# First pair of FFN 1 as float32 products of raw operands, row factor applied behind

**Profile.** How to read it: one execution, slowest core, us unless ns; L and a number is a source line. 1 busy time by engine, 2 the same in 40 slices (tenths; PEclk the granted TensorE clock), 3 DMA queues, 4 the chain that set the end, 5 groups by cost and what they waited for, 6 DMA issues and landing times.

```text
span 533.5 us, 8948 instructions
## 1 busy us (share of the span) xinstructions
PE 524.2 (98%) x3085; PEld 456.2 (86%) x3085; DVE 451.9 (85%) x717; ACT 375.6 (70%) x639; POOL 60.6 (11%) x102
## 2 busy tenths in 40 slices
PE   8999999999999999999999999999999999999995
PEld 6998888888889879998888788899888888888894
DVE  6898999999999884877788756779899999999975
ACT  6866677667677574767997864676577776776754
POOL 1002000000000300442532102000000000000015
PEclk9999999999999999999999999999999999999999
DMA  9877656587565546567635254427655676555602
GB/s 266 313 237 246 181 177 213 177 255 236 177 215 179 178 115 208 161 214 250 238 118 199 79 165 152 158 80 238 215 186 169 218 236 218 173 167 168 219 2 79
DMA packets 69965, 99.68 MB, mean 187 GB/s; under 512 B 1941, under 2 KB 55393, under 8 KB 69938
## 3 DMA queue, kind: packets, MB, share of 16 engines
q1 hardware_dynamic: 68336, 94.48, 54.7%
q0 software_dynamic: 1456, 4.59, 2.6%
q10 hardware_dynamic: 146, 0.27, 0.1%
HBM read 98.27 MB, written 1.06 MB: 186 GB/s over the span
## 4 chain that ended last, share of the span: by engine, by line
PE 87%; ACT 5%; DMA 3%; DVE 2%; issue 1%; SPq 1%; POOL 0%; POOLq 0%; ACTq 0%; DVEq 0%
PE bank L2093 22%; PE bank L2119 15%; PE bank L1946 12%; PE bank L2096 11%; PE bank L1948 11%; PE bank L1947 11%; DMA raw<-in_w_in 2%; ACT decay L1110 1%; ACT w_hi L724 1%; PE bank L2199 1%; DMA x<-in_x 1%; SPq L448 1%; ACT xbc L1128 1%; PE bank L2388 1%; DVE w_lo L1286 0%
## 5 line engine op out<-in xcount | busy, mean ns | idle before, releaser
L1286 DVE TENSOR_TENSOR w_lo<-raw,w_hi 128x1024 fp32r<-128x1024 f32 x126 | 153.8, 1224 | 30.6 <-ACT w_hi L724 30.2
L724 ACT ACTIVATE w_hi<-raw 128x1024 fp32r<-128x1024 f32 x126 | 130.5, 1052 | 14.3 <-PE bank L1948 10.2
L2093 PE MATMUL bank<-hT_both,w_hi 128*128 128x512 f32 x512 | 127.7, 391 | 0.1
L2093 PEld LDWEIGHTS bank<-hT_both,w_hi 128*128 128x128 f32 x512 | 93.8, 188 | 22.5 <-issue 3.1
L2096 PEld LDWEIGHTS bank<-hT_both,w_lo 128*128 128x128 f32 x512 | 69.8, 190 | 5.1
L2096 PE MATMUL bank<-hT_both,w_lo 128*128 128x256 f32 x512 | 71.4, 282 | 0.0
L909 ACT ACTIVATE conv_acc<-bank 128x512 f32<-128x512 f32 x64 | 38.4, 599 | 42.4 <-PE bank L2096 42.4
L1946 PE MATMUL bank<-w_hi,hT_both 128*128 128x512 f32 (+1 forms) x176 | 66.0, 375 | 1.3 <-DVE hT_both L1381 0.9
L1946 PE MATMUL bank<-hT_both,w_hi 128*128 128x256 f32 x224 | 63.8, 285 | 0.0
L1948 PE MATMUL bank<-w_hi,hT_both 128*128 128x512 f32 (+1 forms) x176 | 63.6, 361 | 0.0
L1947 PE MATMUL bank<-w_lo,hT_both 128*128 128x512 f32 (+1 forms) x176 | 63.5, 361 | 0.0
(11 more groups left out here) (308 smaller groups left out, 962.1 us busy)
## 6 DMA issues: line engine op xcount, KB each, us to landing
raw<-in_ffn_w SPq DMA_DIRECT2D x54, 1024.0 KB, 5.4
raw<-in_w_in SPq DMA_DIRECT2D x16, 1024.0 KB, 5.6
kv_tok<-in_ffn_w SPq DMA_DIRECT2D x10, 1024.0 KB, 6.0
raw<-in_w_out SPq DMA_DIRECT2D x6, 1024.0 KB, 4.9
x<-in_x SPq DMA_DIRECT2D x4, 256.0 KB, 3.9
kv_tok<-in_ffn_w SPq DMA_DIRECT2D x4, 256.0 KB, 5.0
z_silu<-in_ffn_w SPq DMA_DIRECT2D x4, 256.0 KB, 5.4
norm_w<-cs_heads POOLq DMA_DIRECT2D x2, 512.0 KB, 6.0
```

The lines of the kernel that those rows point to most:

```text
L724: act.activation(by_tile(dst) if columns else dst, src, ACT.Copy).then_inc(hi_ready, 1)
L1286: dve.tensor_tensor(lo, src, hi, ALU.subtract).then_inc(half_ready, 1)
L2093: pe.matmul(bank[:, GU_BANK, :], w_cols(slot, k)[0], hT_both[:, k, :, :].rearrange("p j l -> p (j l)"), start=k == 0, stop=k == KD - 1, sk ...
```

**Timings so far.**

- time, median of 3 runs: 535.55 us (535.39 to 535.9)
- span of the profiled execution: 533.5 us
- TensorE matmul (PE): 524.2 us busy, 98%
- VectorE (DVE): 451.9 us, 85%
- ScalarE (ACT): 375.6 us, 70%
- GpSimd (POOL): 60.6 us, 11%
- moved by DMA: 99.68 MB, mean 187 GB/s, 69965 packets
- idle time of PE in the first 42 us: 2.9 us
- idle time of PE in the last 13.5 us: 5.8 us

**Reference program.**

```python
def rms_norm(x, w):
    y = xf * lax.rsqrt(jnp.mean(xf * xf, axis=-1, keepdims=True) + EPS)
    return (y * w.astype(jnp.float32)).astype(x.dtype)

def swiglu(h, w1, w3, w2):
    return (jax.nn.silu(h @ w1) * (h @ w3)) @ w2
...
        h = rms_norm(x, ffn1_norm[l])
        x = x + FFN_RESIDUAL_WEIGHT * swiglu(h, ffn1_w1[l], ffn1_w3[l], ffn1_w2[l])
        h = rms_norm(x, mix_norm[l])
        proj = h @ w_in[l]      # then attention heads and SSD heads, joined and sent through w_out
...
        x = x + FFN_RESIDUAL_WEIGHT * swiglu(h, ffn2_w1[l], ffn2_w3[l], ffn2_w2[l])
    return rms_norm(x, final_norm)
```

**Patch.**

- x comes a second time, transposed on the host (`xT`, features on partitions), with the norm weight as 8 columns in front; the row-major x is loaded later in FFN 1, for the residual.
- The first pair's gate and up products are float32 products of xT times the norm weight with raw weights; the row factor is applied behind them (the scale of the silu, and a second factor in the multiplication).
- The sum of squares is taken from the columns: squares on ScalarE, three additions on VectorE, a product with ones on TensorE that leaves the mean in every partition, and a power on GpSimd over 128 elements of each partition. With this row VectorE forms h in columns, which is split for all later pairs, without transposes.
- The sums of w2 for pair 0 come behind both products of the pair on VectorE; the load of this w2 comes behind those of the gate and up weights of pair 1.
- All weights are packed on the host so that each partition of a 1 MB transfer reads 8 KB in one piece; the first pair's weights come in eight transfers of 256 KB with 2 KB for each partition.

```diff
+def by_pairs(w):
+    return w.reshape(KD, P, FI, 2 * P).transpose(2, 1, 0, 3).reshape(FI * P, 2 * HALF)
+def by_row_pairs(w):
+    return w.reshape(-1, 2, P, D).transpose(0, 2, 1, 3).reshape(-1, 2 * D)
+def by_first_rows(w1, w3):
+    both = np.stack([w1[:, 0:2 * P], w3[:, 0:2 * P]]).reshape(2, KD // 2, 2, P, 2, P)
+    return both.transpose(4, 1, 3, 0, 2, 5).reshape(-1, 4 * P)
+def by_columns_of_x(x, norm):
+    xT = x.reshape(TT, P, KD, P).transpose(3, 0, 2, 1).reshape(P, TT * D)
+    return np.concatenate([norm.reshape(KD, P).T, xT], axis=1)
...
         def ffn_load(eng, n, i, kind):
...
-            src = (w1s, w3s)[kind][n].rearrange("(k p) f -> p k f", p=P)[:, :, bass.ts(i, 2 * P)]
-            eng.dma_start(dst.rearrange("p (k f) -> p k f", k=KD), src).then_inc(raw_loaded[s], 16)
+            eng.dma_start(dst, (w1s, w3s)[kind][n][bass.ts(i, P), :]).then_inc(raw_loaded[s], 16)
...
# SyncE
-            load_x(0, 0)
-            load_x(0, 1)
+            for odd in range(2):
+                for b in range(4):
+                    load_rows(odd, b)
+            for j in (3, 4):
+                xT_load(sp, j)
...
                 gate_up_loads(n, 1)
                 if n == 0:
-                    sp.wait_ge(half_ready, 3)
+                    w2_load(0, 0, 0, False)
+                    sp.wait_ge(pair_done, 2)
...
+                    sp.wait_ge(hT_ready, 4)
+                    sp.dma_start(x[:, :, :], x_in.rearrange("(t p) d -> p t d", p=P)).then_inc(x_loaded, 16)
...
# GpSimd
+            for t in range(TT):
+                pool.wait_ge(row_mean_ready, 2 * t + 1)
+                row = row_rstd[:, t, :]
+                pool.tensor_tensor(row, row, minus_half[:, :].to_broadcast([P, P]), ALU.pow).then_inc(row_rstd_ready, 1)
+                pool.wait_ge(row_mean_ready, 2 * t + 2)
+                pool.tensor_tensor(rstd[:, t:t + 1], mean_sq[:, t:t + 1], minus_half[:, :], ALU.pow).then_inc(rstd_ready, 1)
...
# ScalarE, start
+            for j in range(3):
+                xT_load(act, j)
+            for j in range(2):
+                first_square(0, j)
+            first_mean(0)
+            for j in range(2):
+                first_h_hi(0, j)
+            for j in range(2):
+                first_square(1, j)
+            first_mean(1)
...
# ScalarE, first_pair
                 if n == 0:
+                    ffn_hi(n, 1, 0, 0)
+                    pair_silu(n, 0)
+                    for j in range(2):
+                        first_h_hi(1, j)
+                    ffn_hi(n, 1, 0, 1)
+                    pair_silu(n, 1)
+                    left_hi(n, 0, 0)
                     corner_hi(n, 0, 0)
-                    act.wait_ge(pair_used, 1)
-                    ffn_hi(n, 1, 0, 0)
+                    sums_hi_part(n, 0)
+                    sum4_hi(n, 0)
...
# VectorE, first_pair
-                pair_sums(n, 0, 0)
-                pair_sum4(n, 0, 0)
-                pair_mul(n, 0)
+                ffn_lo(n, 1, 0, 0)
                 if n == 0:
-                    ffn_lo(n, 1, 0, 0)
+                    pair_mul(n, 0)
+                    for j in range(2):
+                        first_h_lo(1, j)
+                    ffn_lo(n, 1, 0, 1)
+                    pair_mul(n, 1)
+                    pair_sums(n, 0, 0)
+                    pair_sum4(n, 0, 0)
                     left_lo(n, 0, 0)
                     corner_lo(n, 0, 0)
-                    pair_mul(n, 1)
-                    ffn_lo(n, 1, 0, 1)
                     sum4_lo(n, 0)
...
# VectorE, start
+            for a in range(0, KD, 2):
+                first_weigh(0, a, a + 2)
+            first_sum(0)
+            for j in range(2):
+                first_h(0, j)
+            first_weigh(1, 0, 4)
+            first_h_lo(0, 0)
+            first_weigh(1, 4, 8)
+            first_h_lo(0, 1)
+            first_sum(1)
+            for j in range(2):
+                first_h(1, j)
...
# TensorE
+            def first_product(t, odd, tiles=range(KD)):
+                dst = bank[:, t, odd * 2 * P:(odd + 1) * 2 * P].rearrange("p (w c) -> p w c", w=2)
+                for k in tiles:
...
+                    last = pe.matmul(dst, xT[:, t, k, :], first_rows_w[odd][:, k // 2, :, k % 2, :], start=k == 0,
+                                     stop=k == KD - 1, skip_group_check=True)
+                return last
+            def first_mean(t):
+                pe.wait_ge(ones_ready, 1)
+                pe.wait_ge(sums_of_squares, t + 1)
+                pe.matmul(bank[:, 2, t * P:(t + 1) * P], ones, sqT[:, t, 0, :], start=True, stop=True)
+                pe.matmul(bank[:, 3, t:t + 1], sqT[:, t, 0, :], ones[:, 0:1], start=True, stop=True).then_inc(first_means, 1)
...
                 if n == 0:
-                    norm_transposes(0, 0)
-                    keep_clock(2)
-                    pair_product(n, 0, 0)
-                    pair_product(n, 0, 1, range(KD // 2))
-                    norm_transposes(0, 1)
-                    pair_product(n, 0, 1, range(KD // 2, KD)).then_inc(pair_done, 1)
+                    first_product(0, 0)
+                    first_mean(0)
+                    first_product(0, 1).then_inc(pair_done, 1)
+                    first_product(1, 0, range(6))
+                    first_mean(1)
+                    first_product(1, 0, range(6, KD)).then_inc(pair_used, 1)
+                    first_product(1, 1).then_inc(pair_done, 1)
+                    pe.wait_ge(hT_ready, 4)
```

More of the change, by code:

```diff
@@ L56 @@
 MIX_UNITS = MIX_HALVES // 2
[L57 removed]
+MIX_HALF0 = 4 * (FI - 1)
 MIX_SLOT = (4, 3, 2, 5, 0, 1)
@@ L97, in shape_constants, with by_mixer_units, build @@
     return c
-def build(nc, x_in, w1s, w3s, w2s, norms, w_in, conv_w, conv_b, dt_bias, A_log, D_skip,
-          attn_norm, ssd_norm, w_out, consts, out):
+def by_pairs(w):
[8 more added lines that the diff above has]
+    return np.concatenate([norm.reshape(KD, P).T, xT], axis=1)
+def by_mixer_units(w_in, w_out):
+    rows = w_in.reshape(KD, P, D_IN)
+    units = []
+    for u in range(M_OUT // 2):
+        if by_columns(2 * u):
+            c = 3 * D_ATTN + D_SSM + CONV_ORDER[2 * u - M_CONV] * P
+            part = rows[:, :, c:c + 2 * P]
+        else:
+            c, kk = CHUNK_COL[chunk_of(2 * u)], 4 * (u % 2)
+            part = rows[kk:kk + 4, :, c:c + 512]
+        units.append(part.transpose(1, 0, 2).reshape(P, 2 * HALF))
+    by_rows = by_row_pairs(w_out).reshape(-1, P, 2 * D)
+    units += [by_rows[r // 2] for r in OUT_ROWS[::2]]
+    return np.concatenate(units)
+def build(nc, x_in, xT_in, first_rows, w1s, w3s, w2s, norms, mixer_w, dt_w, conv_w, conv_b, dt_bias, A_log, D_skip,
+          attn_norm, ssd_norm, consts, out):
     f32, f32r = mybir.dt.float32, mybir.dt.float32r
@@ L123, in build @@
         conv_rows = sb("conv_rows", [(TAPS + 1) * CT, P])
-        ROW = 96
-        norm_rows = norm_w[0:ROW + 1, 0, :]
-        ones_rows = mix_w[0:ROW + 1, D:D + P]
+        norm_cols = mix_w[:, 0:KD]
+        ones = mix_w[:, KD + D:KD + D + P]
+        row_rstd = mix_w[:, D_MIX - SEQ:].rearrange("p (t l) -> p t l", t=TT)
         gu_hi = sb("gu_hi", [P, 2, SEQ], f32r)
@@ L168, in build @@
         raw_odd = kv_tok[:, :, :, :].rearrange("p j t d -> p (j t d)")
-        first_w3 = z_silu[:, :, :].rearrange("p t d -> p (t d)")
+        raw_even = z_silu[:, :, :].rearrange("p t d -> p (t d)")
+        xT_raw = [mix_w[:, KD:KD + D], x[:, 1, :]]
+        xT_raw = [v.rearrange("p (k l) -> p k l", k=KD) for v in xT_raw]
+        xT = normed[:, :, 0:D].rearrange("p t (k l) -> p t k l", k=KD)
+        sqT = x_tok[:, :, :].rearrange("p t (k l) -> p t k l", k=KD)
+        h_rows = x[:, :, :].rearrange("p t (k l) -> p t k l", k=KD)
+        first_rows_w = [v.rearrange("p (b w k c) -> p b w k c", b=4, w=2, k=2) for v in (raw_even, raw_odd)]
         flat_m = mix_m[:, :, :].rearrange("p h l -> p (h l)")
@@ L204, in build @@
         skip16, alog16 = (small[:, j, :] for j in range(2))
-        x_loaded = [sem(f"x_loaded{j}") for j in range(2 * TT)]
+        xT_loaded = [sem(f"xT_loaded{j}") for j in range(5)]
+        x_loaded = sem("x_loaded")
         ident_loaded = sem("ident_loaded")
-        rows_loaded = [[[sem(f"rows_loaded{odd}{kind}{low}") for low in range(2)] for kind in range(2)] for odd in range(2)]
-        top_hi_ready = sem("top_hi_ready")
-        top_ready = sem("top_ready")
+        rows_loaded = [[sem(f"rows_loaded{odd}{b}") for b in range(4)] for odd in range(2)]
         zeros_ready = sem("zeros_ready")
         ones_ready = sem("ones_ready")
-        rows_cleared = sem("rows_cleared")
-        norm_spread = sem("norm_spread")
-        first_weighed = sem("first_weighed")
+        xT_ready = sem("xT_ready")
+        sums_of_squares = sem("sums_of_squares")
+        first_means = sem("first_means")
+        row_mean_ready = sem("row_mean_ready")
+        row_rstd_ready = sem("row_rstd_ready")
+        h_ready = sem("h_ready")
         consts_loaded = sem("consts_loaded")
```

(130 more changed lines are left out.)

166 lines of the change are left out of this document (45 added, 121 removed).

**Outcome.** Run time went up by 8.3%.

The changed kernel takes 580.3 us (579.55 to 580.63, 4 runs) against 535.63 us of the kernel before in the same comparison: 8.3% slower, ratio 1.0834 with a 95% interval of 1.0819 to 1.0849. The forecast was 535.8 us with a range up to 539.4 us, so the loss of 44.7 us is far outside it.

A forecast was written before the change was run, and what follows sets the result against it. The prediction took the kernel as bound by TensorE, nearly without idle time after the first pair of FFN 1. Sum: 535.55 + 0.7 (later down product) - 0.4 (packed weights), about 535.8 us, range 532.8 to 539.4.

The forecast's parts named there:

- row factors of the second token tile: Start of the kernel, first 30 us: these factors were put at 17 us, ahead of 13 us of VectorE work.
- strongest way to slower: Power on GpSimd over 128 elements a partition instead of one: at 3 us each, two in the chain, about 539 us.
- VectorE does not gain: First pair: w2 sums and splits take 13 us, last operand near 30.2 instead of 28.53 us, down product 0.7 us later.
- Float32 products: First pair: 32 products of 256 columns, about 0.45 us each, 14.4 us in all, end near 20 us; TensorE gains 1.6 us.
- Packed weights: Weight transfers: packing shortens transfers that TensorE hardly waits for, a gain of 0.4 us.

**Why the prediction was wrong.**

**The main cause.** The row factor is computed on GpSimd as a power over 128x128 elements, twice, one behind the other in the chain of the start. One such power takes 20.74 us. With a multiplication of the same operands in its place it took 0.40 us and the kernel 539.0 us instead of 580.3; with the power over 32 of 128 columns it took 5.43 us and the kernel 549.28 us; with a power over one column for each tile and the row spread by a product of ones with a diagonal, nothing left out, the kernel took 540.49 us. So some 40 of the 44.7 us are this operation: two powers are 2 x (20.74 - 0.40) = 40.7 us longer than two multiplications.

**The step that failed.** The forecast put the row factors of the second token tile at 17 us, with two powers over 128 columns in the chain before that. No row stood behind their price: the trace of before shows a power over one column only, 0.57 us. The factors were there at 62.2 us; with a multiplication of 0.40 us in place of each power they were there at 18.9 us, so 17 us held next to nothing for the powers. The forecast named this operation as its strongest way to slower, but with 3 us each and about 539 us in all. Both figures are too small: 3 us had no row either, and two powers at 3 us instead of 0.57 us, both in the chain as it says, are 4.9 us on top of 535.8, or 540.7 us, outside its range of 532.8 to 539.4 us. The 0.57 us for one column left open whether it was start-up or work. It was mostly work: 0.159 us for each column, and about 0.4 us besides (20.74 - 128 x 0.159). With the one-column cost taken as a rate, the upper bound was 128 x 0.57 = 73 us for one power, so the range was far too narrow. The GPSIMD Engine Reference of the Trainium skill (section 3.1, Elementwise) gives about 2.6 cycles an element for a two-input operation; at the 1.2 GHz it counts with that is an estimate of 0.28 us for 128 elements. The multiplication took 0.40 us in all, 0.12 us above the estimate, and no run here separates its start-up; the power, at 20.74 us, took some fifty times as long as the multiplication, and the section has no figure for it.

**What else hung on it.** The second tile's work stood behind the first power in VectorE's order, and TensorE, idle from 15.2 to 34.9 us, came back at half clock. These windows of the changed kernel show it (bounds and length in us, then busy time and records of PE, PEld, DVE, ACT and POOL, then the granted clock, the DMA share and GB/s), with the row of VectorE that ends the second tile's sum of squares:

```profile
15.00:20.00 5.00, 0.15 (x1) 0.00 (x0) 0.00 (x0) 0.00 (x0) 5.00 (x1) 1.00 0.82 342
20.00:25.00 5.00, 0.00 (x0) 0.00 (x0) 0.00 (x0) 0.00 (x0) 5.00 (x1) 0.52 0.00 0
...
35.00:40.00 5.00, 5.00 (x12) 4.03 (x13) 3.01 (x6) 0.98 (x2) 0.00 (x0) 0.50 0.00 0
40.00:45.00 5.00, 5.00 (x25) 4.40 (x24) 0.00 (x0) 3.22 (x5) 3.53 (x1) 0.94 0.00 0
...
36.61 1.47 DVE L1371 TENSOR_TENSOR x_tok<-x_tok 128x512 f32<-128x512 f32 x3
```

Twelve records of the second tile took 5.49 us there and 2.75 us at full clock, in the kernel with the multiplication. The mean behind them started at 40.22 us, while the sum that it needs was ready at 38.08 us, so of these 2.7 us about 2.1 put off the second power. The clock was low again behind the second wait, of 20.97 us: from the first product of the next pair to the first down product it is 8.49 us (66.32 to 74.81 us), against 6.18 us (23.13 to 29.31 us) in the kernel before. That cost little, since VectorE had the last operand of the down product ready only at 74.52 us. TensorE: Matmul & The Clock Gate, in the Trainium skill (Part 1), has the two levels, 1.2 GHz after idling and 2.4 GHz when busy; the trace agrees with 0.50 and 1.00. With the second tile weighed, squared and summed ahead of the wait, powers unchanged, the kernel took 572.79 us in its one run: this order, with the clock that it lost, was worth 7.5 us beside a slow power.

**VectorE does not gain: right, and under-sized.** The forecast had the last operand of the first down product at 30.2 us against 28.53 us before, by 13 us of operations on VectorE from the second tile's factor, and 0.7 us of loss. With a multiplication in place of the power the chain ran from 18.95 to 31.66 us, 12.7 us, so its length was right. Its start was 2 us late. TensorE began the down product at 31.81 us against 29.31 us, 2.5 us later, and behind its wait of 2.16 us it took 1.6 us more at half clock; 0.7 us less from the loop over pairs on leaves 3.4 us between the two traces, and 3.5 us between the timed runs. That this rest hangs on VectorE's chain was then shown, on the kernel with the diagonal (540.49 us): with the second tile's squares and mean moved ahead, and no product saved, the chain started 2.83 us earlier and the kernel took 536.69 us; with three operations moved behind the operand, the wait only moved to a later product, where it was 1.86 us, and the kernel took 540.2 us. The last 1.2 us over the kernel before (535.52 us beside these runs) were not taken apart.

**Float32 products: price right, gain not there.** Eight products of 256 columns took 3.62 us at full clock, 0.45 us each as forecast. But the forecast had them done near 20 us, h split near 21.5 us and TensorE 1.6 us ahead at the first product of the next pair. With the multiplication in place of the power they were done at 22.4 us; the first tile's products, from 5.10 us on, waited for VectorE, which itself was idle for 1.34 and 1.04 us for the transfers of x. The low part of h was ready at 23.16 us, and the first product of the next pair started at 23.22 us, after a wait of 0.82 us for it, against 23.13 us in the kernel before.

**Packed weights: in keeping with the forecast of 0.4 us, not shown.** The part behind the start, from the loop over pairs to the end, takes 493.0 us against 493.6 us, and 492.9 to 493.1 us in the traces of the six variants of the changed kernel, with 16875 instead of 69965 packets. But 493.6 us is one trace, the timed runs of the kernel before spread over 1.3 us (534.76 to 536.07), and no run had the packing alone. TensorE had little to gain there: outside its first 42 and last 13.5 us it was idle for 0.6 us in the kernel before (533.5 - 524.2 - 2.9 - 5.8).

**What to carry to other kernels.**

A duration seen at one element says nothing of the duration at 128: before a forecast rests on an operation in a new shape, the two bounds (all start-up, all rate) have to be written down, and when they are 0.6 and 73 us, the range has to be wide or the operation kept out of the chain. An expensive operation such as a power belongs on as few elements as it has distinct values: here the 128 factors of a tile, one for each token, were computed in all 128 partitions, and one column and a product of ones with a diagonal gave the same row for 1.5 us more than a multiplication in place of the power. And where an engine that is already full takes the work of a faster start, the start gains nothing: even with the power repaired and the mean moved ahead, the kernel was 0.27% slower than before.

**What the runs showed of the hardware.**

- A power on GpSimd over 128 partitions costs 0.159 us for each column (0.57 us at 1, 5.43 at 32, 20.74 at 128), a multiplication of the same 128x128 elements 0.40 us in all.
- The length of a short wait did not decide the clock behind it. TensorE came back at half clock (0.50 in the windows) from waits of 2.16 and 1.88 us in two kernels, and kept 1.00 over a wait of 1.89 us in a third. These windows are of the kernel with the diagonal, behind 1.89 us, and of the one with the second tile's mean moved ahead besides, behind 1.88 us:

```profile
34.00:36.00 2.00, 1.87 (x9) 1.17 (x7) 1.97 (x7) 0.33 (x1) 0.00 (x0) 1.00 0.63 258
...
32.00:34.00 2.00, 2.00 (x6) 1.51 (x6) 1.97 (x6) 0.63 (x1) 0.00 (x0) 0.50 0.99 418
```

- From the first down product to the loop over pairs the first of these takes 11.15 us and the second 12.22 us (10.62 us in the kernel before), so the lost clock costs about 1.1 us there. The timed runs fit: with the mean moved ahead, seven of ten runs took 536.5 to 537.0 us at a mean granted clock of 0.996 to 0.998, and three took 537.6 to 537.8 us at 0.994 to 0.995, about 1 us apart. The one trace of this kernel is of the slower group (0.994); no trace of the faster group is on record, so that the difference is this stretch is likely and not shown.
